# Slot tables by matrix products of 0/1 rows, a router product moved by one tile, and expert queues in paired order

### Which function is being tuned?

```python
x = _layer_norm(ALPHA * x + g1 * mixed, p['ln1_g'], p['ln1_b'])
h = x * (1 + sc2) + sh2
aff = jax.nn.sigmoid((h @ w_router).astype(jnp.float32))
_, eidx = lax.top_k(aff + b_router, TOP_K_EXPERTS)          # 6 of 64
gates = take_along_axis(aff, eidx); gates = gates / sum(gates) * ROUTED_SCALE
# sort the 6528 (token, expert) pairs by expert, pad each expert's list to whole blocks:
slot_tok = jnp.full((n_slots,), n_tok).at[dest].set(token)
slot_gate = jnp.zeros((n_slots,)).at[dest].set(gate)
# each block of slots goes through its expert; results are added up by token
y = swiglu(h_pad[slot_tok], w_e1[e], w_e3[e], w_e2[e]) * slot_gate
ffn = segment_sum(y, slot_tok) + swiglu(h, w_s1, w_s3, w_s2)
x = _layer_norm(ALPHA * x + g2 * ffn, p['ln2_g'], p['ln2_b'])
```

### What was edited?

Four things change together. (1) In the out stage the router product of tile i is issued after the projection of tile i+2 instead of right after tile i's transposes. (2) In the route stage the scatters, the DRAM table and its reading back go. DVE makes two arrays of 0/1 rows for each of the six choices of a token (`hot`), one for the slot's row and one for its step, the latter also times token number and gate; PE adds up 54 products of them in one bank, between the shared expert's last three tiles. DVE computes the choices earlier, ahead of the weights' table. (3) The queues are filled with experts in falling order of their block counts, and the two queues of a pair get a run from the front and one from the back of that order. The order comes from a comparison of keys and one more product on PE (`exc_ps`). (4) SP loads all six first experts inside the route stage, each after the one before has landed, the fourth after the shared expert's last product; the loads for the final stage come after all experts; `y` gets two buffers.

```diff
@@ out stage, tensor
             for i in range(NTL):
                 if i + 1 < NTL:
                     mixed(i + 1)
+                if i >= 1:
+                    affinity(i - 1)
                 pe.wait_ge(h2_made, i + 1)
                 ... (eight transposes)
-                pe.wait_ge(hT_act, 2 * i + 2)
-                if i >= 2:
-                    pe.wait_ge(aff_made, i - 1)
-                for k in range(KD):
-                    mm = pe.matmul(psum[0:r, 6 + i % 2, 0:EXPERTS], mixT[:, k, cols_of(i)], wr[:, k], ...)
-                mm.then_inc(aff_ps, 1)
+            affinity(NTL - 1)     # the same wait and products, in a function
@@ route stage, sync
-            sp.dma_start(scr["slots"]..., dflt[:])
             sp.wait_ge(tab_made, 1)
-            fetch(0)
-            fetch(1)
-            sp.wait_ge(scattered, 16 * TOPE * NTL)
-            sp.dma_start(st[:], scr["slots"].rearrange("(b p) c -> b p c", p=P)).then_inc(st_land, 16)
-            for rank in range(2, PRE):
-                sp.wait_ge(wx_land[rank % 2], 32)
-                sp.wait_ge(w2_land[rank % 2], 16)
+            for rank in range(QUEUES):
+                if rank >= 1:
+                    sp.wait_ge(wx_land[(rank - 1) % 2], 32 * ((rank + 1) // 2))
+                    sp.wait_ge(w2_land[(rank - 1) % 2], 16 * ((rank + 1) // 2))
+                if rank == PRE:
+                    sp.wait_ge(dn_ps, NTL)
                 fetch(rank)
@@ route stage, gpsimd
-            for i in range(NTL):
-                for k in range(TOPE):
-                    nc.gpsimd.indirect_dma_start(out=scr["slots"], ..., in_=meta[0:n, i, k])
@@ route stage, vector
-            seq(nc.vector.tensor_tensor_scan(inc[:], one[:], nb[:], 0.0, ALU.mult, ALU.add))
+            seq(nc.vector.scalar_tensor_tensor(key[:], nb[:], float(EXPERTS), number[:], ALU.mult, ALU.subtract))
+            nc.vector.tensor_scalar(more[:], key[0:EXPERTS], key_at[0:EXPERTS], None, ALU.is_lt)
+            ...
+            dve.wait_ge(exc_ps, 1)
-            seq(... sub[:, 0:1], queue[:], length[:], turn[:, 0:1], ALU.mult, ALU.add))
+            seq(... sub[:, 0:1], run[:], length[:], turn[:, 0:1], ALU.mult, ALU.add))
+            (the loop over the six choices, and the places, moved ahead of tab_made)
+            def hot(k):
+                rh, sh = row_hot[k % 2], step_hot[k % 2]
+                shape, wide = [P, NTL, P], [P, NTL, STEPS]
+                if k >= 2:
+                    dve.wait_ge(placed, k - 1)
+                nc.vector.tensor_tensor(rh, rows[:].unsqueeze(1).broadcast_to(shape),
+                                        row_at[:, k].unsqueeze(2).broadcast_to(shape), ALU.is_equal)
+                seq(nc.vector.tensor_tensor(sh[:, :, 0:STEPS], rows[:, 0:STEPS]..., step_at[:, k]..., ALU.is_equal))
+                seq(nc.vector.tensor_tensor(sh[:, :, STEPS:], sh[:, :, 0:STEPS], choice[:, 1, k]..., ALU.mult))
+                nc.vector.tensor_tensor(sh[:, :, 0:STEPS], sh[:, :, 0:STEPS], tok_f[:]..., ALU.mult
+                                        ).then_inc(hot_made, 1)
+            hot(0); hidden(5); ...; hot(1); (tab_made); hidden(6); hot(2); hot(3); hidden(7); hot(4); hot(5); hidden(8)
@@ route stage, tensor
+                if i == 1:
+                    pe.wait_ge(more_made, 1)
+                    pe.matmul(psum[:, 7, 0:EXPERTS], spread[:], more[:], start=True, stop=True).then_inc(exc_ps, 1)
-                if i == 3:
+                if i == 5:
                     pe.wait_ge(pick_made, 1)
+                if i >= 6:
+                    for k in (2 * (i - 6), 2 * (i - 6) + 1):
+                        pe.wait_ge(hot_made, k + 1)
+                        for t in range(NTL):
+                            m = tile_rows(t)
+                            mm = pe.matmul(psum[:, 6, 0:2 * STEPS], row_hot[k % 2][0:m, t], step_hot[k % 2][0:m, t], ...)
+                        mm.then_inc(placed, 1)
@@ expert stage
-        y = sb("y_x", [P, D])
+        y = sb("y_x", [P, 2, D])
-            for rank in range(PRE, QUEUES):
-                ... (the loads of ranks 3 to 5)
-            load_final(sp, a, scr, w_next)
             ... (loop over the other ranks)
+            load_final(sp, a, scr, w_next)
```

More of the change, by code:

```diff
@@ L2296, in _, with affinity @@
             pe.wait_ge(mod_land, 16 * (3 * (1 + NB) + 3))
+            def affinity(i):
+                r = rows_of(i)
+                pe.wait_ge(hT_act, 2 * i + 2)
+                if i >= 2:
+                    pe.wait_ge(aff_made, i - 1)
+                for k in range(KD):
+                    mm = pe.matmul(psum[0:r, 6 + i % 2, 0:EXPERTS], mixT[:, k, cols_of(i)], wr[:, k],
+                                   start=(k == 0), stop=(k == KD - 1))
+                mm.then_inc(aff_ps, 1)
             mixed(0)
@@ L2398, in route_phase @@
         ysh = sb("ysh", [P, 2, D])
-        sc, sel, eq, rk, gate, slots, fresh = (sb(n, [P, NTL, EXPERTS]) for n in (
-            "sc", "sel_e", "eq_e", "rk", "gate", "slots", "fresh"))
+        dense = sb("dense", [P, 7, NE])
+        sc, sel, eq, rk, gate, slots, fresh = (dense[:, i].rearrange("p (t e) -> p t e", t=NTL) for i in range(7))
+        flat_dense = dense[:].rearrange("p i w -> p (i w)")
+        row_hot = [flat_dense[:, i * NTL * P:(i + 1) * NTL * P].rearrange("p (t c) -> p t c", t=NTL) for i in range(2)]
+        step_hot = [flat_dense[:, 2 * NTL * P:2 * NTL * P + 2 * NTL * STEPS].rearrange("p (t c) -> p t c", t=NTL),
+                    sb("step_hot", [P, NTL, 2 * STEPS])[:]]
         v8 = sb("v8", [P, NTL, 8])
@@ L2407, in route_phase @@
         idx = sb("idx", [P, TOPE, NTL], I32)
-        meta = sb("meta", [P, NTL, TOPE, 2])
+        row_i, col_i = sb("row_i", [P, P], I32), sb("col_i", [P, TOPE, NTL], I32)
+        rows, row_at, step_at = sb("r_rows", [P, P]), sb("row_at", [P, TOPE, NTL]), sb("step_at", [P, TOPE, NTL])
+        filled, empty, empty_at = sb("filled", [P, STEPS]), sb("empty", [P, STEPS]), sb("empty_at", [P, 1])
         tok_i, tok_f = sb("tok_i", [P, NTL], I32), sb("tok_f", [P, NTL])
-        dflt_i = sb("dflt_i", [P, STEPS], I32)
-        dflt = sb("dflt", [P, STEPS, 2])
         part_i, part_f = sb("part_i", [P, 1], I32), sb("part_f", [P, 1])
@@ L2420, in route_phase @@
         want = sb("r_want", [P, 2, 3])
+        number, key, key_at, nb_at = (
+            sb("r_number", [P, EXPERTS]), sb("r_key", [P, EXPERTS]), sb("r_key_at", [P, 1]), sb("r_nb_at", [P, 1]))
+        more, spread = sb("r_more", [EXPERTS, EXPERTS]), sb("r_spread", [EXPERTS, P])
         junk_e, junk_t = sb("junk_e", [P, EXPERTS]), sb("junk_t", [P, TURNS])
@@ L2423, in route_phase @@
         cum, odd, odd_i = sb("r_cum", [1, STEPS]), sb("r_odd", [1, STEPS]), sb("odd_i", [1, STEPS], I32)
+        total, trio, lane, run = (sb("r_" + n, [P, 1]) for n in ("total", "trio", "lane", "run"))
         cuts, span = sb("r_cuts", [P, QUEUES - 1]), sb("r_span", [P, 1])
         place, place_q, place_r = (sb("r_" + n, [P, TOPE, NTL]) for n in ("place", "place_q", "place_r"))
-        st = sb("slot_tab", [STEPS, P, 2])
-        iota_made, aff_sig, dflt_made, dflt_out = (sem(n) for n in (
-            "iota_made", "aff_sig", "dflt_made", "dflt_out"))
+        iota_made, aff_sig = sem("iota_made"), sem("aff_sig")
         up_ps, silu, hid_made, hT_ps, hT_made, dn_ps, y_read = (sem(n) for n in (
@@ L2432, in route_phase @@
         y_out = [sem(f"sh_out{i}") for i in range(2)]
-        sel_made, cnt_ps, tab_made, meta_made, scattered, st_land, st_ps = (sem(n) for n in (
-            "chosen", "cnt_ps", "steer_made", "meta_made", "scattered", "st_land", "st_ps"))
+        sel_made, cnt_ps, tab_made, hot_made, placed = (sem(n) for n in (
+            "chosen", "cnt_ps", "steer_made", "hot_made", "placed"))
+        more_made, exc_ps = sem("more_made"), sem("exc_ps")
         change_made, rank_ps, pick_made, pick_ps = (sem(n) for n in ("change_made", "rank_ps", "pick_made", "pick_ps"))
@@ L2467, in _ @@
             nc.gpsimd.iota(rank_i[:], pattern=[[1, FETCHES]], base=0, channel_multiplier=0)
-            nc.gpsimd.iota(dflt_i[:], pattern=[[1, STEPS]], base=0, channel_multiplier=STEPS).then_inc(iota_made, 1)
-            pool.wait_ge(dflt_out, 16)
-            pool.wait_ge(meta_made, 1)
-            for i in range(NTL):
-                n = tile_rows(i)
-                for k in range(TOPE):
[L2474 to L2477, removed]
+            nc.gpsimd.iota(row_i[:], pattern=[[1, P]], base=0, channel_multiplier=0).then_inc(iota_made, 1)
         @block.scalar
@@ L2534, in _ @@
             nc.vector.tensor_copy(ranks[:], rank_i[:])
+            nc.vector.tensor_copy(number[:], rank_i[:, 0:EXPERTS])
             nc.vector.memset(one[:], 1.0)
+            nc.vector.tensor_copy(rows[:], row_i[:])
             seq(nc.vector.memset(fresh[:, :, 0:1], 0.0))
-            nc.vector.tensor_scalar(dflt[:, :, 0], dflt_i[:], float(TRASH), None, ALU.add).then_inc(dflt_made, 1)
```

(123 more changed lines are left out.)

38 lines of the change are left out of this document (9 added, 29 removed).

### What did one profiled run look like?

One profiled execution on the slowest core, in us unless ns is written; L12 is line 12 of the kernel. 1 busy time (PEld: TensorE's weight loads), 2 busy tenths in 40 slices (PEclk: granted clock), 3 DMA queues, 4 the chain that ended last, 5 costly groups with the idle time before them and its releaser, 6 DMA issues. The chain is left out here.

```text
span 2676.3 us, 30259 instructions
## 1 busy us (share of the span) xinstructions
PE 2179.5 (81%) x9232; PEld 1146.4 (43%) x9233; DVE 944.5 (35%) x2090; ACT 649.8 (24%) x1361; POOL 422.2 (16%) x586
## 2 busy tenths in 40 slices
PE   4899915967657697997899793699999999989985
PEld 1566715631134574443566451233333333333332
DVE  6100073779699632222643450111111111111116
ACT  2100002246587451213311110111111111111114
POOL 0000030010000000000043207122222222222220
PEclk8899956978657798998888796799999999999997
DMA  9400010011000003434123330898789888987957
GB/s 373 192 0 0 0 50 4 1 38 32 0 1 1 1 1 158 186 131 153 43 73 114 144 134 18 337 315 272 250 281 302 307 313 287 341 279 243 317 146 267
DMA packets 88150, 408.43 MB, mean 153 GB/s; under 512 B 22087, under 2 KB 27163, under 8 KB 59132
## 3 DMA queue, kind: packets, MB, share of 16 engines
q1 hardware_dynamic: 59284, 293.27, 28.5%
q0 software_dynamic: 27552, 109.65, 15.0%
q10 hardware_dynamic: 1232, 4.46, 0.4%
HBM read 352.35 MB, written 64.09 MB: 156 GB/s over the span
## 5 line engine op out<-in xcount | busy, mean ns | idle before, releaser
L2936 PE MATMUL psum<-wx,hT_x 128*64 128x512 f32 x2208 | 503.1, 608 | 50.4 <-DMA wx<-in_w_e 37.6
L2936 PEld LDWEIGHTS psum<-wx,hT_x 128*64 128x64 f32 x2208 | 185.3, 140 | 367.7 <-issue 367.7
L2978 PE MATMUL psum<-wx,hidT_x 128*64 128x512 f32 x1104 | 252.2, 598 | 1.3 <-ACT hidT_x L2879 1.3
L2862 DVE COPY hT_x<-psum 128x512 f32<-128x512 f32 x69 | 47.7, 692 | 570.4 <-PE psum L2923 570.4
L2879 ACT COPY hidT_x<-psum 128x256 f32<-128x256 f32 x69 | 25.7, 372 | 509.5 <-PE psum L2962 509.5
L2291 PE MATMUL psum<-wx 128*128 128x512 f32 (+1 forms) x288 | 138.7, 644 | 1.5 <-PEq L1970 1.5
L2978 PEld LDWEIGHTS psum<-wx,hidT_x 128*64 128x64 f32 x1104 | 73.8, 136 | 127.4 <-issue 117.6
L2913 DVE TENSOR_SCALAR y_x<-psum,slot_gate 128x512 f32<-128x512 f32 x69 | 51.8, 751 | 202.7 <-PE psum L2978 182.3
L2852 POOL DMA_INDIRECT scr_acc<-y_x,add_idx x69 | 110.6, 1603 | 33.4 <-issue 33.4
L1672 PE MATMUL psum<-ident,sm 128*128 128x128 f32 x288 | 53.0, 318 | 75.8 <-ACT sm L1624 49.4
L2291 PEld LDWEIGHTS psum<-wx 128*128 128x128 f32 (+1 forms) x288 | 85.2, 299 | 49.8 <-issue 24.8
(11 more groups left out here) (655 smaller groups left out, 3367.6 us busy)
## 6 DMA issues: line engine op xcount, KB each, us to landing
wx<-in_w_e SPq DMA_DIRECT2D x198, 1024.0 KB
wa<-in_w_ada SPq DMA_DIRECT2D x8, 3072.0 KB, 12.8
xt<-in_x_prompt SPq DMA_DIRECT2D x16, 512.0 KB, 12.6
f<-scr_acc SPq DMA_DIRECT2D x16, 512.0 KB, 14.3
scr_acc<-zero SPq DMA_DIRECT2D x11, 512.0 KB, 16.9
w<-in_w_in SPq DMA_DIRECT2D x1, 5392.0 KB
wx<-in_w_out SPq DMA_DIRECT2D x2, 2048.0 KB
scr_x<-x POOLq DMA_DIRECT2D x8, 512.0 KB, 3.0
```

The costliest lines, as they stand in the source:

```text
L2936: mm = pe.matmul(psum[at, 2 + par, :].rearrange("p (j f) -> p j f", j=2), hT[:, par, k, at], w13[:, :, k], start=(k == 0), stop=(k == KD - 1))
L2978: mm = pe.matmul(psum[at, 5 + c, :], hidT[:, k, at], w2[:, k, c * 512:(c + 1) * 512], start=(k == 0), stop=(k == 1))
```

### How long did it take before?

| | |
|---|---|
| time, median of 3 | 2674.63 us (2673.05 to 2674.67) |
| profiled execution, its own time | 2678.06 us |
| its span in the trace | 2676.3 us |
| mean granted PE clock | 0.879 |
| busy: PE, PEld, DVE, ACT, POOL | 81%, 43%, 35%, 24%, 16% |
| out stage, first router product to last | 1349.3 to 1518.9 us |
| shared expert's first product | 1525.2 us |
| weights' table ready on DVE | 1578.7 us |
| 54 scatters to the slot table | 1600.9 to 1667.7 us |
| first instruction of the expert stage | 1687.7 us |
| first product on gathered rows | 1700.8 us |
| all 69 steps, then final stage | to 2676 us |

### Faster or slower?

Change in run time: -1.7%.

The changed kernel takes 2626.27 us (median of 4 runs, 2624.69 to 2629.99) against 2673.84 us (4 runs): 47.6 us less, a ratio of 0.9828 with a 95% interval of 0.9811 to 0.9845. Beside the experiments the kernel before took 2671.73 us (13 runs, 2669.20 to 2676.84).

The account below looks back on a forecast made before the run. PE was taken to bound all three changed stages, so only its idle time and added work count. Gains of 12 (out), 12 (route), 22 (expert) and 6 us (clock) sum to 52 us, so 2622 us; range 2592 to 2656 us, 8 times in 10.

Parts of the forecast that it names:

- The out stage: Out stage: the router product no longer waits for ACT's copies, 1.5 us a tile, in eight of nine tiles: 12 us.
- the term for the clock: All stages: a higher granted clock with fewer gaps may give some 6 us more.
- The route stage: Route stage: the scatters go, products and a wait for loads come; 12 us gained of the idle time.
- some 66 us: Route stage: PE's idle time, from waits of 25.8 and 23.7 us and 17.1 us until the first gathered rows.
- the new products: Route stage: 108 passes (54 products) come to PE, at 135 ns or more each: 15 to 27 us, so 20.
- a new wait for weight loads: End of route stage: fourth load waits for the shared expert's last product, fifth must land; two serial loads, about 20 us.
- 17.1 us for the first gathered rows: Up to the first gathered rows: PE's wait of 17.1 us, shrinking a little, within the 12 us gained.
- DVE's 0/1 rows: Route stage: making the 0/1 rows costs DVE about 26 us, mostly beside the shared expert.
- the way to the slower side: Route and expert stages: late weights' table stalls PE, serial loads delay the end, loads bunch; near 2690 us; slower 0.05.
- The expert stage: Expert stage: pairing spreads expert changes to about one a step; of 37.6 us waiting for weights, 22 us gained.
- the second result buffer gives nothing: Expert stage: the second `y` buffer gives nothing, as no wait for `y` stands among the rows.

Follow-up runs that it names:

- a third trace with the same route code: The kernel before with only the out stage changed (router product one tile later): 2648.86 us, ratio 0.9918 to the kernel before.

### Why was the prediction right or wrong?

The time (2626.27 us measured) came out near the forecast of 2622 us, but the terms did not: two parts made the kernel faster and the one that gives the change its name made no difference.

The out stage was put at 12 us for the removed wait, and fewer gaps at 6 us for a better clock in all stages together. With the out stage's change alone the kernel took 22.9 us less (2648.86 against 2671.73 us). The wait fell by 12.2 us (13.9 to 1.7), as said; the term for the clock was too small. After the transposes PE stopped for 1.7 us a tile for ACT's copies, and the projections behind that ran part of their time at the lower clock (0.50 granted at the start of one such group): 32 of them took 15.2 to 16.4 us where they take 14.0 to 15.2 us without the stop, 7.6 us less over the stage. A third part was not foreseen: the last tile's wait for DVE fell from 6.2 to 3.2 us. The Trainium skill ("TensorE: Matmul & The Clock Gate", "HAM oscillation — how this bites in real kernels") tells of a kernel in which PE's repeated waits for transfers lower its clock, so that the products behind each wait start slow; its waits are longer than the 1.7 us here. The granted clock of this stage, 0.88 before and 0.91 after, agrees in direction, and for these shorter stops already.

The route stage was put at 12 us: out of "some 66 us" in which PE stood idle, about 20 go to the new products, about 20 to a new wait for weight loads, and most of 17.1 us for the first gathered rows stay. This step failed: the idle time was mis-sized. With the slot tables by products, the loads as the change places them and the two result buffers alone, the kernel took 2671.47 us against 2671.73 us, a ratio of 0.9999 (0.9989 to 1.0009). The 66 us came from one trace, and that execution was not a typical one: in a second trace of the kernel before, PE waits 37.4 us for the slot table and 18.1 us for the first gathered rows, 55.5 us together, and a third trace with the same route code has 37.3 and 18.1 us. Eleven us less idle time is nearly the whole 12 us that were counted as gained. From the 55.5 us the changed kernel's budget closes: 36.8 us of waiting are left (24.7 us up to the expert stage's first instruction and 12.1 us more for the gathered rows), and the 108 passes that place tokens and gates on PE took 18.0 us (9.1 and 8.9 us in the groups by line), so 55.5 - 36.8 - 18.0 leaves 0.7 us. By the lengths of the stages the route stage got 3.6 us shorter than in that second trace, and with the number order the steps of the expert stage got as much longer (895.0 and 896.8 us, against 891.6 to 893.0 us without this part); why is open. The other terms of this step were sized well. The 18.0 us stand against 20 forecast. DVE's 0/1 rows took 24.9 us against 26, beside the shared expert. The two loads one after the other, issued at 1625.9, 1637.5 and 1648.1 us, took 22 us from the first issue to the third, against 20.

That the weight loads, issued one after the other, are what holds the route stage's end, as the prediction said, was shown directly: with the loads of the fourth to sixth expert moved back behind the stage's end, and nothing else changed, the changed kernel took 2611.90 us, 14.4 us less, and the expert stage began at 1630.4 instead of 1649.8 us. So the removed scatters did free time on PE; the new products took 18 us of it, and the new wait for loads most of what was left. With those three loads moved the route stage took 158.6 us, against 178.1 us in the second trace of the kernel before, so the new tables do pay once no load holds the stage's end. Of the way to the slower side that the prediction named, one more piece came: the weights' table was ready 77.3 us after the shared expert's first product, where it had been 53.5 us. It stalled PE nowhere: in front of the shared expert's second products PE waits 4.1 us in nine times, at most 0.5 us.

The expert stage was put at 22 us, because experts ordered by block count and paired from both ends would spread the weight loads to about one a step. With the experts put back into number order, all else as changed, the 69 steps took 895.0 instead of 877.1 us and the kernel 24.5 us more. By the steps the paired order is worth 17.9 us, of which waits for weights are 9.1 us (38.4 to 29.3) and shorter stretches at the lower clock behind long waits about 7 us. The direction and nearly the size were right. The loads came only somewhat more evenly: of those in the expert stage 10 instead of 14 were issued less than 8 us after the one before, and 7 waits of over 1.5 us remain where there were 11. That the second result buffer gives nothing agrees with the same steps of 895.0 and 896.8 us, which have it and are not shorter; it was not tried by itself.

The main cause of the measured 47.6 us is thus the out stage's moved router product (22.9 us alone) together with the paired order (17.9 us by the steps, 24.5 us by the medians); the slot tables' new method, with its loads where the change puts them, added nothing within 3 us. That the forecast came out so near is in part luck, because two errors cancelled: the out stage gave 22.9 us where 12 and a part of 6 were counted, and the route stage none of its 12.

### What carries over to other kernels?

A stall in one trace is one sample: look whether that execution's own time is typical, and take a second trace, before a long wait goes into a sum. When work leaves an idle engine's path, count three things: the wait that is really there, the work that moves onto the busy engine, and the next wait that ends the stage; here 55.5 us became 18 us of products and 36.8 us of a new wait. An issuing engine that waits inside a stage for transfers that only the next stage needs holds all engines where they meet; move such loads behind the meeting point.

### What did the runs show of the hardware?

A short stop of PE can cost more than itself. In the out stage of the kernel before, a wait of 1.68 us was followed by a granted clock of 0.50 and by projections that took up to 2.35 us longer than without the wait; over the stage the projections lost 7.6 us beside the 12.2 us of waits. How long a wait is does not tell what it costs: in the expert steps of the kernel before, a wait of 2.33 us was followed by products that took 8.78 us (granted clock 0.58 in their first 4 us), and one of 2.68 us by products at the usual 7.09 us (granted clock 1.00). An expert's weights, about 3 MB loaded alone, took 10.6 and 11.7 us from one issue to the next, so loads issued one after the other moved some 280 GB/s (estimated from 3.1 MB in 11 us); with two loads issued together in the kernel before, the transfers reached 423 GB/s in a stretch of 4.75 us, with a smaller transfer beside them. Ahead of all changed code, the start of the out stage lay between 1314.6 and 1322.1 us in seven traces, so a difference of a few us between two traces needs the stage it lies in.
